# Spreading one tile's layer norm over the last pieces of attention, with a fourth early output product

**Profile.** The page is one execution under the profiler, slowest core; times in us unless marked ns, Lnnn a source line. Parts: engine busy times, 40 slices in busy tenths (PEclk is TensorE's granted clock), DMA queues, the critical chain, the costliest instruction groups (busy, mean ns, idle before and its releaser), DMA issues.

```text
span 1279.3 us, 19016 instructions
## 1 busy us (share of the span) xinstructions
PE 1090.2 (85%) x7162; PEld 667.1 (52%) x7162; DVE 517.7 (40%) x1330; ACT 303.3 (24%) x691; POOL 112.6 (9%) x152
## 2 busy tenths in 40 slices
PE   7999993799999089999899998999979569999910
PEld 3686442444444046777788875556545234444400
DVE  2570345111111463488545557556233601111155
ACT  0102122111111131423334330455211311111111
POOL 0010003000000300000211112210000200000030
PEclk9999996899999589999999997999989779999965
DMA  9468009899992712122322242863400889999351
GB/s 358 190 246 151 1 20 353 312 375 365 360 360 89 264 66 99 34 94 75 90 73 73 74 132 89 301 225 134 182 33 0 322 344 348 360 377 354 114 197 66
DMA packets 85381, 246.28 MB, mean 193 GB/s; under 512 B 9489, under 2 KB 50497, under 8 KB 66721
## 3 DMA queue, kind: packets, MB, share of 16 engines
q1 hardware_dynamic: 63584, 150.53, 33.3%
q0 software_dynamic: 17088, 77.64, 16.7%
q10 hardware_dynamic: 4608, 16.78, 3.3%
HBM read 205.63 MB, written 58.16 MB: 206 GB/s over the span
## 4 chain that ended last, share of the span: by engine, by line
PE 82%; DVE 9%; DMA 4%; issue 3%; ACT 1%; POOL 1%; POOLq 0%; DVEq 0%; SPq 0%; ACTq 0%
PE bank L1207 17%; PE bank L1143 10%; PE bank L1227 9%; PE bank L1353 8%; PE bank L1277 5%; PE bank L1450 4%; PE bank L1295 3%; PE bank L1197 2%; PE bank L1327 2%; DVE acc L2260 2%; DVE stat L2056 1%; PE bank L1134 1%; PE bank L1703 1%; PE bank L1728 1%; PE bank L1157 1%
## 5 line engine op out<-in xcount | busy, mean ns | idle before, releaser
L1143 PE MATMUL bank<-ring,cat 128*128 128x512 f32 (+1 forms) x320 | 141.9, 597 | 1.3 <-ACT cat L1844 1.3
L1207 PE MATMUL bank<-ring,work 128*128 128x512 f32 x256 | 114.1, 597 | 0.0
L1353 PE MATMUL bank<-xT,ring 128*128 128x288 f32 x448 | 110.9, 407 | 0.0
L2240 DVE TENSOR_TENSOR work<-work,bank 128x256 f32<-128x256 f32 x32 | 13.5, 421 | 219.0 <-ACT work L1823 219.0
L1353 PEld LDWEIGHTS bank<-xT,ring 128*128 128x128 f32 x448 | 84.6, 190 | 24.1 <-issue 1.5
L1143 PEld LDWEIGHTS bank<-ring,cat 128*128 128x128 f32 (+1 forms) x320 | 56.4, 181 | 74.2 <-issue 74.1
L1207 PEld LDWEIGHTS bank<-ring,work 128*128 128x128 f32 x256 | 48.2, 193 | 54.2 <-issue 54.2
L1277 PE MATMUL bank<-xT,ring 128*128 128x288 f32 x256 | 63.1, 407 | 0.0
L1134 PE MATMUL bank<-const,x 128*128 128x128 f32 (+1 forms) x120 | 18.4, 309 | 51.7 <-DVE x L2074 51.7
L1823 ACT ACTIVATE work<-bank 128x256 f32<-128x256 f32 x32 | 12.3, 385 | 207.7 <-PE bank L1207 207.7
L1197 PE MATMUL bank<-const,work 128*128 128x128 f32 x256 | 36.4, 291 | 29.2 <-DMA work<-xrows 29.2
(11 more groups left out here) (426 smaller groups left out, 1863.1 us busy)
## 6 DMA issues: line engine op xcount, KB each, us to landing
ring<-in_stream_dram SPq DMA_DIRECT2D x71, 1024.0 KB, 7.7
cat<-in_stream_dram SPq DMA_DIRECT2D x16, 1024.0 KB, 9.5
work<-xrows ACTq DMA_DIRECT2D x32, 512.0 KB, 5.6
xT<-in_stream_dram SPq DMA_DIRECT2D x16, 1024.0 KB, 9.0
work<-in_stream_dram SPq DMA_DIRECT2D x16, 1024.0 KB, 10.4
yrows<-work POOLq DMA_DIRECT2D x32, 512.0 KB, 9.3
by_batch<-in_pages_dram SPq DMA_DIRECT2D x128, 128.0 KB, 2.4
xrows<-work POOLq DMA_DIRECT2D x1, 8192.0 KB, 27.9
```

What stands on the lines that cost most here:

```text
L1143: i = pe.matmul(bank(n)[0:ROWS[tile], :], cat[:, k, tok(tile)], slot(w[k // 4], 4, 512)[:, k % 4, :], start=(k == 0), stop=(k == KC - 1))
L1207: i = pe.matmul(bank(n), xgT[:, e % 2, k, :], sparse_slot(layer, 3 * e + k // 4, 4, 512)[:, k % 4, :], start=(k == 0), stop=(k == KC - 1))
L1353: i = pe.matmul(bank(n + s)[:, 0:nn], slot(w, KC, 256)[:, k, P * (m % 2):P * (m % 2) + P], xT[:, k, a:a + nn], start=(k == 0), stop=(k == ...
```

**Timings so far.**

| what | value |
| --- | --- |
| time, median of three runs | 1279.44 us (1279.08 to 1280.24) |
| the profiled execution's own time | 1281.06 us |
| its span in the profile | 1279.3 us |
| PE (TensorE) busy | 1090.2 us, 85% of the span |
| DVE (VectorE) busy | 517.7 us, 40% |
| ACT (ScalarE) busy | 303.3 us, 24% |
| chain that ended last, share of PE | 82% |

**Task.**

```python
def _layernorm(x, g, b):
    mu = xf.mean(-1, keepdims=True)
    var = jnp.mean(jnp.square(xf - mu), -1, keepdims=True)
    return (xf - mu) * lax.rsqrt(var + LN_EPS) * g + b

def _odd_mixer(x, ...):
    y_c = _rwkv7(...)                                  # 512 columns
    o_lat = _mla_attend_prompt(...) / _mla_attend_paged(...)
    y_d = jnp.einsum('blhc,hcn->blhn', o_lat, wuv)     # 512 columns
    return jnp.concatenate([y_c, y_d], -1) @ w_out     # 1024 x 1024

x = _layernorm(ALPHA * x + _odd_mixer(x, ...), g, b)
x = _layernorm(ALPHA * x + _moe(x, ...), g, b)         # router, 16 experts, top 2
```

**Patch.** The norm of tile 0 of layer 1 is taken out of `norm_output` and ScalarE's `mixture`, and becomes three pieces of `ATTENTION`: `stats` (row statistics, VectorE), `scale` (ScalarE's square root and scaling, with VectorE's reciprocal) and `affine` (VectorE, times gain and plus bias). `p1` also becomes a piece of `ATTENTION`, between `oT` and `ydS`. The rest of `FRONT` for layer 1 begins with `mT0`, `o2`, `rt0`, `mT1`; before, it began with `mT0`, `p1`, `rt0`, `o2`, `mT1`.

```diff
-    return out + [("Sb", last), ("Eb", last), ("1.o", 0), ("Tb", last), ("1.p", 0), ("Ob", last), ("1.o", 1), ("oT", last),
-                  ("ydS", 0)]
+    return out + [("Sb", last), ("Eb", last), ("1.o", 0), ("Tb", last), ("1.p", 0), ("stats", 0), ("Ob", last), ("scale", 0),
+                  ("1.o", 1), ("oT", last), ("affine", 0), ("1.p", 1), ("ydS", 0)]
...
-EARLY = [0, 3]
+EARLY = [("o", 0), ("p", 0), ("o", 1), ("p", 1)]
+FRONTS = [FRONT, [("mT", 0), ("o", 2), ("rt", 0)] + FRONT[FRONT.index(("mT", 1)):]]
...
-                for kind, at in FRONT[EARLY[layer]:]:
+                for kind, at in FRONTS[layer]:
...
                 for tile in range(NT):
-                    norm(2 * layer, tile)
+                    if (layer, tile) != (1, 0):
+                        norm(2 * layer, tile)
...
+                elif name == "scale":
+                    norm(2, at)
...
             def norm_output(layer, tile):
                 k = 2 * layer
+                if (layer, tile) == (1, 0):
+                    return
                 for half in range(2):
-                    if ("op"[half], tile) not in FRONT[:EARLY[layer]]:
+                    if layer == 0 or ("op"[half], tile) not in EARLY:
                         add_output(layer, half, tile)
...
+                elif name == "stats":
+                    for half in range(2):
+                        landed(dve, job(f"1.{'op'[half]}{at}"), 1)
+                    row_stats(2, at)
+                elif name == "scale":
+                    scale_rows(2, at)
+                elif name == "affine":
+                    affine(2, at)
```

More of the change, by code:

```diff
@@ L224 @@
          ("mT", 4), ("rt", 4), ("pos", 1)]
-EARLY = [0, 3]
+EARLY = [("o", 0), ("p", 0), ("o", 1), ("p", 1)]
+FRONTS = [FRONT, [("mT", 0), ("o", 2), ("rt", 0)] + FRONT[FRONT.index(("mT", 1)):]]
+assert sorted(EARLY + FRONTS[1]) == sorted(FRONT)
 BATCHES = [(0, 3), (3, NT)]
@@ L267 @@
                 reserve(f"{name}{at}", ATT_JOBS[name])
-    for kind, tile in FRONT[EARLY[layer]:]:
+    for kind, tile in FRONTS[layer]:
         reserve(f"{L}{kind}{tile}", 2 if kind == "mT" else 1)
```

**Effect.** New time over old: 0.9938, so faster.

| | before | after |
| --- | --- | --- |
| time, median of six runs | 1279.84 us | 1272.18 us |
| ratio, 95% interval | | 0.9938 (0.9926 to 0.995) |
| the profiled execution's own time | 1281.06 us | 1273.45 us |
| its span | 1279.3 us | 1271.6 us |
| from the start of the first output product to the end of the last | 94.23 us | 84.98 us |

The change made the kernel 7.7 us faster (0.6%). The last two lines of the table are read from the chain of waits: the first product of tile 0 starts at 907.37 us before and 907.73 us after, the last product of tile 4 ends at 1001.60 and 992.71 us. The times of start differ by chance: nothing ahead of them was changed, and when the change was run a second time the stage started at 904.76 us. So the stage that the change touches gave 9.25 us.

What follows compares the result with a forecast made beforehand. TensorE's chain of products was taken to bound the kernel; 0.62 - 0.1 us for the copy, 6.83 us for the stand and 1.1 + 0.65 us for the clock, about 9.0 us off, gave 1270.5 us, range 1268.8 to 1273.2.

Steps and rivals of the forecast that it cites:

- What bounds the stretch: Whole kernel: TensorE's chain of products sets the time, unbroken but for the 0.62 and 6.83 us stands ending the attention.
- The clock: Behind the stand before tile 0's turn: full clock saves 1.1 us on the turn and 0.65 us on the next product.
- The sum on the path: On TensorE's path at the end of layer 1's attention: copy, stand and clock together take off about 9.0 us.
- The slack of tile 1's norm: Before tile 1's turn: norm ready near 949 to 949.5 us, needed near 952 us, so 2.5 us to spare.
- the copy: Before the head products: ScalarE's copy of the last transposed head outputs hides under tile 1's second product, saving 0.62 - 0.1 us.
- The feared wait for the norm's parameters: Tile 0's affine step, parameters landing 25 us late, holds VectorE ahead of tile 1's eviction: about 1284 us; slower 0.03.
- the shift should reach the end: Behind the changed stretch: order is the old one, TensorE busy 169.94 of 170 us in the experts' stage, so the gain survives.

**Why the prediction was right.**

**What bounds the stretch.** The prediction said that TensorE's chain is unbroken but for one stand, 6.83 us at the end of the attention while VectorE and ScalarE normalise tile 0, with 0.62 us ahead of it for a copy. That holds for the output products, and it is the main cause: with tile 0's norm spread over earlier pieces, and tile 1's second output product moved ahead of tile 0's turn, TensorE ran that stretch without a stand, and the stage from the first output product to the end of the last fell from 94.23 to 84.98 us. It does not hold behind them: TensorE also stands 4.67 us for tile 4's norm and 14.12 us for the rows scattered to the experts. These stands were there before and after (4.67 and 14.66 us), so they passed the gain on, but the prediction did not count them. With the product in its new place but the norm in the old one, the stand of 6.84 us was back and the kernel took 1279.92 us against 1280.81, no gain that shows.

**The clock.** The prediction counted 1.1 us for the turn and 0.65 us for the product behind it, both slow at the lower clock after the stand. In the change the two together took 1.69 us less (1.97 and 7.61 us before, 1.02 and 6.87 after). With the stand of the kernel before filled by 7 products whose result nobody reads, and the useful work untouched, the stage was 1.62 us shorter; with twice as many, the turn came 5.38 us later but the stage ended only 3.55 us later, so 1.83 us came back. The term was right. It is the price of one execution, though: a stand of 6.84 us, in the kernel with only the product moved into the attention, cost about 3.2 us (turn 1.97 and product 8.97 us, where 0.87 and 6.87 are the full-clock times), because the granted clock stayed at 0.50 longer after the restart; the stand before cost 1.84 us by the same count. The Trainium skill, page "TensorE: Matmul & The Clock Gate", section "Part 1: The HAM clock gate", says of a kernel's start that the number of its products that run slow varies from run to run. For the restart behind a stand the traces here show the like: in two executions of the change itself, the first expert's product took 7.73 and 8.12 us behind waits of 14.66 and 13.73 us.

**The sum on the path.** Forecast about 9.0 us (0.5 for the copy, 6.83 for the stand, 1.75 for the clock; the terms add to 9.1), measured 9.25 us in the stage, and 9.25 again when the change was run a second time. The slack of tile 1's norm was forecast at 2.5 us and measured at 2.8 us (norm done at 948.98, turn at 951.77 us). The feared wait for the norm's parameters did not come: the affine step started right after the eviction ahead of it, at 935.24 us.

**To the end of the kernel.** The step that "the shift should reach the end" holds in the main. The time fell by 7.7 us (6.4 to 9.5 by the interval), 1272.18 us for the forecast 1270.5, and the rest of the span took 278.9 us for 277.7: 0.45 us more in the scatter of the rows to their experts and 0.68 us in the first expert's product, which starts at the low clock (granted 0.50) after TensorE's wait of 14.66 us. Another 0.36 us is a later start of the stage, by chance. In the second run of the change the time was 1270.64 us, the scatter was faster than before (4.36 us) and the product slower again (8.12 us). In eight profiles of seven kernels the product took 6.88 to 8.12 us. The three that gained most have 7.58 to 8.12, but one that gained nothing has 7.85, so whether the change or chance lengthened it was not settled. The range of 1268.8 to 1273.2 us held both medians.

**What the prediction did not see.** It treated the two halves of the change as one. They are two ways to the same gain, not two gains. The norm spread alone, with the product left behind the turn, took 6.68 us off the stage (1274.13 us against 1280.81): the copy's 0.62 us stayed, and the turn still waited 1.76 us, since VectorE's affine step came after an eviction with no product left to cover it. The product put directly ahead of the turn, with the norm left whole where it was, took 8.52 us off (1271.43 us against 1280.81), because a product of 7 us covers a norm of 6.2 us, with 0.13 us to spare. That reordering gives nine tenths of what the whole change gives in the stage.

**What to carry to other kernels.**

When the engine that sets the end stands for a chain on other engines, look first for work behind the stand that does not depend on it, and put it ahead: here one product of 7 us moved by one place covered a norm of 6.2 us, and splitting the norm over earlier pieces, with the product one place further ahead, added only the last 0.7 us. Where the product goes matters more than that it is early: put ahead of the head products, with the norm left behind them on VectorE, it covered nothing, and the stand of 6.84 us stayed. Add to the price of such a stand what the lower clock costs behind it (here 1.6 to 1.8 us on 6.8, and 3.2 us in one execution), and read the gain from the stage itself, which repeated to 0.01 us where the medians of whole runs moved by 1.5 us.

**What the runs showed of the hardware.**

A product of 128x128 by 128x512 in f32 stands in the trace as two records, of 0.43 to 0.44 us each at the granted clock 1.00: 14 of them stood as 28 and took 12.21 us. A stand of 6.83 us dropped the granted clock from 1.00 to 0.50; after one of 1.76 us it still read 1.00, and the product behind took 7.03 us in the timeline. How long the clock stays low after the restart differed between executions of two kernels with stands of one length (6.83 and 6.84 us): the product behind the turn took 7.61 us in one and 8.97 us in the other.
